# Past keys turned by VectorE in place and scored from 32x32 tiles of TensorE

**Profiler page.** One profiled execution on the slowest core, in us unless ns is written; L12 is line 12 of the kernel. 1 busy time (PEld: TensorE's weight loads), 2 busy tenths in 40 slices (PEclk: granted clock), 3 DMA queues, 4 the chain that ended last, 5 costly groups with the idle time before them and its releaser, 6 DMA issues.

```text
span 692.2 us, 10941 instructions
## 1 busy us (share of the span) xinstructions
PE 609.8 (88%) x3948; PEld 391.7 (57%) x3948; DVE 267.1 (39%) x566; ACT 158.4 (23%) x321; POOL 104.5 (15%) x189
## 2 busy tenths in 40 slices
PE   6999999997997899999999988998998787778684
PEld 5777677454666577765555455665665443444331
DVE  1562259317546566554536641011011000000267
ACT  2001452125244444450000111111111111111122
POOL 6000000012005344400000021121221111111000
PEclk9999999999999999999999899999999999999887
DMA  9530301228106799960698959999999999999583
GB/s 249 200 133 8 121 1 40 112 90 317 66 0 248 274 326 384 392 220 1 246 424 339 407 197 397 419 414 417 415 416 418 418 418 415 416 419 396 207 306 116
DMA packets 57136, 186.93 MB, mean 270 GB/s; under 512 B 10644, under 2 KB 14740, under 8 KB 48387
## 3 DMA queue, kind: packets, MB, share of 16 engines
q1 hardware_dynamic: 43440, 151.44, 56.8%
q0 software_dynamic: 11328, 29.01, 11.5%
q10 hardware_dynamic: 2322, 5.90, 2.1%
HBM read 176.80 MB, written 18.42 MB: 282 GB/s over the span
## 4 chain that ended last, share of the span: by engine, by line
PE 66%; SPq 11%; DMA 8%; DVE 6%; issue 4%; ACT 3%; ACTq 0%; POOLq 0%; DVEq 0%
PE ps L755 12%; PE ps L1080 11%; PE ps L1004 6%; PE ps L1103 6%; PE ps L804 4%; SPq L410 4%; PE ps L769 4%; SPq L406 4%; DMA arena<-in_w_up_e_dram 3%; PE ps L876 3%; DMA arena<-in_cache_k_dram 3%; SPq L407 2%; PE ps L957 2%; PE ps L1030 2%; PE ps L911 2%
## 5 line engine op out<-in xcount | busy, mean ns | idle before, releaser
L1080 PE MATMUL ps<-arena 128*64 128x256 f32 x1088 | 124.2, 384 | 16.6 <-DMA arena<-in_w_up_e_dram 15.8
L1080 PEld LDWEIGHTS ps<-arena 128*64 128x64 f32 x1088 | 88.8, 138 | 56.9 <-DMA arena<-in_w_up_e_dram 18.5
L1801 DVE TENSOR_TENSOR arena<-ps,arena 128x128 f32<-128x128 f32 x34 | 9.9, 292 | 205.8 <-ACT arena L1346 205.8
L755 PE MATMUL ps<-arena 128*128 128x288 f32 x352 | 85.9, 407 | 0.1
L1103 PE MATMUL ps<-arena 128*64 128x512 f32 x272 | 63.8, 610 | 22.9 <-issue 10.2
L755 PEld LDWEIGHTS ps<-arena 128*128 128x128 f32 x352 | 66.7, 190 | 18.8 <-issue 0.5
L1103 PEld LDWEIGHTS ps<-arena 128*64 128x64 f32 x272 | 22.0, 139 | 53.5 <-issue 53.5
L547 POOL DMA_DIRECT2D arena<-in_cache_v_dram x64 | 34.8, 543 | 59.6 <-issue 37.1
L655 POOL DMA_INDIRECT y_rows<-arena x17 | 17.2, 1012 | 173.0 <-ACT arena L1353 156.6
L1004 PE MATMUL ps<-arena 128*128 128x512 f32 x96 | 42.7, 596 | 0.0
L876 PE MATMUL ps<-arena 128*128 128x128 f32 x256 | 36.2, 280 | 3.6 <-ACT arena L1283 2.1
(11 more groups left out here) (322 smaller groups left out, 774.5 us busy)
## 6 DMA issues: line engine op xcount, KB each, us to landing
arena<-in_w_gate_e_dram SPq DMA_DIRECT2D x34, 1024.0 KB, 16.3
arena<-in_w_up_e_dram SPq DMA_DIRECT2D x34, 1024.0 KB, 23.6
arena<-in_w_down_e_dram SPq DMA_DIRECT2D x34, 1024.0 KB, 24.8
arena<-in_cache_k_dram SPq DMA_DIRECT2D x64, 256.0 KB, 7.9
arena<-in_cache_v_dram POOLq DMA_DIRECT2D x64, 256.0 KB, 7.1
arena<-in_w_in_dram SPq DMA_DIRECT2D x4, 2048.0 KB, 8.7
arena<-in_w_out_dram SPq DMA_DIRECT2D x2, 2048.0 KB, 20.1
x_rows<-arena ACTq DMA_DIRECT2D x8, 512.0 KB, 8.8
```

Source lines behind the costliest of these rows:

```text
L755: last = mm(ps[:, b + h, 0:HALF], win[n % 2][:, k, m * P:(m + 1) * P], xT[:, k, h * HALF:(h + 1) * HALF], start=k == 0, stop=k == KD - 1)
L1080: last = mm(ps[fh * 64:fh * 64 + 64, u, 0:256], xTm[:, k, u * CAP:(u + 1) * CAP], gu[:, :, k, fh * P:(fh + 1) * P], start=k == 0, stop=k = ...
```

**Old kernel.**

| What | Before |
|---|---|
| median time | 694.11 us |
| profiled execution, span | 692.2 us |
| TensorE (PE) busy | 609.8 us, 88% |
| VectorE (DVE) busy | 267.1 us, 39% |
| ScalarE (ACT) busy | 158.4 us, 23% |
| key transposes on PE (L876), x256 | 36.2 us busy |
| key copies by DVE (L1568), x32 | 22.1 us busy, 690 ns each |
| key copies by ACT (L1283), x32 | 18.7 us busy, 585 ns each |
| first sample's score matmuls start | 228.25 us |
| last sample's score matmuls end | 299.95 us |

**Task.**

```python
k_past = cache_k[l, page_table].reshape(Bd, past, N_HEADS, 2, QK_DIM)
v_past = cache_v[l, page_table].reshape(Bd, past, N_HEADS, V_DIM)
...
def _attn_sample(q, k_new, v_new, k_past, v_past, lam):
    Sd = q.shape[1]
    P = k_past.shape[1]
    scale = QK_DIM ** -0.5
    s_past = jnp.einsum('bqhmd,bkhmd->bhmqk', q, k_past).astype(F32) * scale
    s_new = jnp.einsum('bqhmd,bkhmd->bhmqk', q, k_new).astype(F32) * scale
    causal = jnp.tril(jnp.ones((Sd, Sd), dtype=bool))
    s_new = jnp.where(causal, s_new, -jnp.inf)
    w = _diff_weights(jnp.concatenate([s_past, s_new], axis=-1), lam)
    return (jnp.einsum('bhqk,bkhv->bqhv', w[..., :P], v_past.astype(F32))
            + jnp.einsum('bhqk,bkhv->bqhv', w[..., P:], v_new.astype(F32)))
```

**Change tried.** VectorE turns each page in place, in 32x32 blocks, in place of TensorE's transposes and both engines' copies. A 32x32 block then has 32 dimensions on partitions and 32 keys in its columns, so the past scores of a head come from matmuls with 32 contraction rows and 32 stationary columns, four of them (c) added up in PSUM. The keys of partitions 32r to 32r+31 (a quarter of the sample's keys, 256 of them) go to PSUM bank r. A sample has 64 such matmuls of 256 columns; in key buffer 1, which lies in two pieces, 128 of 128 columns. In the program the four heads of one quarter stand next to each other. The new tokens' scores are 8 matmuls of 32 columns. The queries have to stand on all four groups of 32 partitions: TensorE replicates them in two of the prompt's steps, ScalarE copies them out, GpSimd puts each sample's into place. Keys get a fourth buffer, ScalarE copies all nine transposed blocks of the exponentials, the load of ln1_g moves behind the samples, and w_out's halves and the last keys are issued in another order. Parts of the diff that only rename, place or drop buffers and waits are left out.

```diff
...
+KBUF = [0, 1, 2, 3, 0, 1, 3, 1]
...
-        kpages = [pages((A_WIN + NPG * W, 8)), pages((A_QZ + NH * SEQ, 4), (A_V1 + NPG * W, 3), (A_BD + W, 1)), pages((A_WIN, 8))]
+        kstarts = [[A_WIN + NPG * W], [A_QZ + NH * SEQ, A_K1], [A_WIN], [A_XL]]
+        kruns = [[area(at, NPG // len(run), W) for at in run] for run in kstarts]
+        kpages = [[run[:, g, :] for run in runs for g in range(NPG // len(runs))] for runs in kruns]
...
+        qrep = area(A_LN, 4, NB * NH * SD)
+        qcur = area(A_BD + W, NH, 4, 32)
...
                     sp.wait_ge(s_pj, 33)
+                elif b == 3:
+                    sp.wait_ge(s_pvp, len(STEPS))
                 else:
-                    sp.wait_ge(s_ktp[1], 4 * (b - 2))
+                    sp.wait_ge(s_sc, last_in_buffer(b) + 1)
                 for g in range(NPG):
-                    sp.dma_start(kpages[b % 3][g], ck[bass.ds(at[g] * PAGE, PAGE), :]).then_inc(s_kin[b % 3], 16)
-
-            for b in range(NB):
+                    sp.dma_start(kpages[KBUF[b]][g], ck[bass.ds(at[g] * PAGE, PAGE), :]).then_inc(s_kin[KBUF[b]][g // 4], 16)
+
+            for b in range(NB - 1):
...
-            sp.wait_ge(s_ktp[1], 4 * (NB - 2))
+            sp.wait_ge(s_sc, 3)
             sp.dma_start(wout[:, 0:KD // 2, :], wo[:, 0:KD // 2, :]).then_inc(s_wo[0], 16)
-            sp.wait_ge(s_ktp[1], 4 * (NB - 1))
+            keys(NB - 1)
+            sp.wait_ge(s_sc, 5)
             sp.dma_start(wout[:, KD // 2:, :], wo[:, KD // 2:, :]).then_inc(s_wo[1], 16)
 
+            sp.wait_ge(s_qc, 2 * NB)
+            sp.dma_start(lng, A["ln1_g"][0:1, :].to_broadcast([P, D])).then_inc(s_lng, 16)
...
-                q.wait_ge(s_sc, b)
-                q.wait_ge(s_cst, 3)
-                g.tensor_copy(qcur, qd[:, b, :, :] if isinstance(b, int) else
-                              arena[:, bass.ds(A_QD + b * (NH * 32), NH * 32)].rearrange("p (h c) -> p h c", h=NH)).then_inc(s_qc, 1)
-
+                if b:
+                    q.wait_ge(s_sc, b)
+                else:
+                    q.wait_ge(s_endc, 3)
+                for m in range(2):
+                    g.tensor_copy(qcur[:, :, 2 * m:2 * m + 2, SD * m:SD * m + SD].rearrange("p h c s -> p c h s"),
+                                  qrep[:, 2 * m:2 * m + 2, b * NH * SD:(b + 1) * NH * SD].rearrange("p c (h s) -> p c h s", s=SD)).then_inc(s_qc, 1)
...
+            def replicas(m):
+
+                pe.wait_ge(s_endc, m + 1)
+                for c in range(2):
+                    at = 64 * m + 32 * c
+                    for r in range(4):
+                        last = mm(ps[32 * r:32 * r + 32, 5, c * 256:(c + 1) * 256], ident[:, at:at + 32], qd[:, :, :, SD * m:SD * m + SD], start=True, stop=True)
+                last.then_inc(s_endp, 1)
...
-            def keys_transpose(b, u, g, first=False):
-                if g == 0:
-                    pe.wait_ge(s_kin[b % 3], 16 * NPG * (b // 3 + 1))
-
-                if not (first and g < 2):
-                    pe.wait_ge(s_ktc[g % 2], 4 * b + g // 2)
-                for h in range(NH):
-                    last = tr(ps[:, 3 + g % 2, h * P:(h + 1) * P], kpages[b % 3][g][:, h * P:(h + 1) * P], ident)
-                last.then_inc(s_ktp[g % 2], 1)
-
             def sample_scores(b):
-                pe.wait_ge(s_qc, b + 1)
-                pe.wait_ge(s_exs, b)
-                pe.wait_ge(s_cst, 3)
-                for c in range(3):
-                    pe.wait_ge(s_ktc[0], 4 * b + (2, 3, 4)[c])
-                    pe.wait_ge(s_ktc[1], 4 * b + (1, 3, 4)[c])
+                if b:
+                    pe.wait_ge(s_exs, b)
+                for c in range(2):
                     for h in range(NH):
-                        last = mm(ps[32 * h:32 * h + 32, c, 0:384], qcur[:, h, :], kT[:, h, c * 384:(c + 1) * 384], start=True, stop=True)
+                        mm(ps[32 * h:32 * h + 32, c, 256:288], qd[:, b, h, :], ktnew[:, h, 32 * c:32 * c + 32], start=True, stop=True)
+                pe.wait_ge(s_qc, 2 * b + 2)
+                pe.wait_ge(s_kt4, 4 * b + 4)
+                runs = kruns[KBUF[b]]
+                n = 256 // len(runs)
+                for c in range(4):
+                    for i, run in enumerate(runs):
+                        for r in range(4):
+                            rows_ = slice(32 * r, 32 * r + 32)
+                            for h in range(NH):
+                                last = mm(ps[32 * h:32 * h + 32, r, i * n:(i + 1) * n], qcur[rows_, h, c, :],
+                                          run[rows_, :, h * P + 32 * c:h * P + 32 * c + 32], start=c == 0 and i == 0, stop=c == 3 and i == len(runs) - 1)
                 last.then_inc(s_sc, 1)
...
-            def sample(b, u, first=False, last=False):
-
-                if not last:
-                    keys_transpose(b + 1, 1 - u, 0)
-                    keys_transpose(b + 1, 1 - u, 1)
+            def sample(b, u, first=False):
+
                 if not first:
                     sample_values(b - 1, 1 - u)
-                if not last:
-                    keys_transpose(b + 1, 1 - u, 2)
-                    keys_transpose(b + 1, 1 - u, 3)
-                probs_transpose(b, u, 0)
-                probs_transpose(b, u, 1)
-                if not last:
-                    for g in range(4, NPG):
-                        keys_transpose(b + 1, 1 - u, g)
-                probs_transpose(b, u, 2)
+                for grp in range(3):
+                    probs_transpose(b, u, grp)
                 if first:
                     o_transpose(pe, NT - 2)
                 else:
                     combine(b - 1, 1 - u)
-                if not last:
-                    sample_scores(b + 1)
-
-            for g in range(NPG):
-                keys_transpose(0, 0, g, True)
+                sample_scores(b + 1)
+
             pe.wait_ge(s_dc, 2)
...
-                for h in range(2):
+                for h in (1, 0):
+                    if h == 0 and half == 0:
+                        pe.wait_ge(s_exs, NB)
...
+            def replicas_out(m):
+                act.wait_ge(s_endp, m + 2)
+                a.copy(qrep[:, 2 * m:2 * m + 2, :].rearrange("p c n -> p (c n)"), ps[:, 5, :]).then_inc(s_endc, 1)
...
-            def keys_out(b, g):
-                act.wait_ge(s_ktp[0], 4 * b + g // 2 + 1)
-
-                act.wait_ge(s_sc, b)
-                a.copy(kT[:, :, g * P:(g + 1) * P], ps[:, 3, :].rearrange("p (h c) -> p h c", h=NH)).then_inc(s_ktc[0], 1)
+                if b:
+                    act.wait_ge(s_pvs, b)
+                k0, k1 = ((0, 4), (4, 8), (8, 9))[grp]
+                a.copy(pT[:, k0:k1, :], ps[:, 5 + grp % 2, 0:(k1 - k0) * P].rearrange("p (k c) -> p k c", c=P)).then_inc(s_pta, 1)
 
             def sample(b, u, last=False):
-                if not last:
-                    keys_out(b + 1, 0)
                 act.wait_ge(s_mxs, b + 1)
-                a.activation(pes[u].rearrange("p (c k) j -> p c (k j)", c=3), ps[:, 0:3, 0:384], ACT.Exp,
+                a.activation(pes[u].rearrange("p k (r c) -> p r k c", r=4), ps[:, 0:4, 0:288].rearrange("p r (k c) -> p r k c", c=32), ACT.Exp,
                              bias=coef[:, u:u + 1], accum_out=coef[:, 2 + u:3 + u]).then_inc(s_exs, 1)
                 if last:
                     gelu()
-                else:
-                    keys_out(b + 1, 2)
-                probs(b, 0)
-                if not last:
-                    keys_out(b + 1, 4)
-                    keys_out(b + 1, 6)
-                probs(b, 2)
-
-            for g in range(0, NPG, 2):
-                keys_out(0, g)
+                for grp in range(3):
+                    probs(b, grp)
...
-            def keys_out(b, g):
-                dve.wait_ge(s_ktp[1], 4 * b + g // 2 + 1)
-                dve.wait_ge(s_sc, b)
-                v.tensor_copy(kT[:, :, g * P:(g + 1) * P], ps[:, 4, :].rearrange("p (h c) -> p h c", h=NH)).then_inc(s_ktc[1], 1)
+            def keys_turn(b, part):
+
+                if part % 2 == 0:
+                    dve.wait_ge(s_kin[KBUF[b]][part // 2], 64 * uses(b))
+                for page in kpages[KBUF[b]][2 * part:2 * part + 2]:
+                    last = v.transpose(page, page)
+                last.then_inc(s_kt4, 1)
...
-                dve.wait_ge(s_cst, 3)
-                new = ps[:, 2, 256:384]
-                v.tensor_tensor(new, new, bigm[:, bass.ds(56 - 8 * b, P)], ALU.add).then_inc(s_msk, 1)
+                new = ps[:, 0:2, 256:288]
+                v.tensor_tensor(new, new, bigm[:, 56 - 8 * b:120 - 8 * b].rearrange("p (r c) -> p r c", c=32), ALU.add).then_inc(s_msk, 1)
                 dve.wait_ge(s_msk, b + 1)
-                dve.wait_ge(s_cst, 3)
-                v.tensor_reduce(coef[:, u:u + 1], ps[:, 0:3, 0:384], AX.XY, ALU.max, negate=True).then_inc(s_mxs, 1)
+                v.tensor_reduce(coef[:, u:u + 1], ps[:, 0:4, 0:288], AX.XY, ALU.max, negate=True).then_inc(s_mxs, 1)
                 if not last:
```

(85 more changed lines are left out.)

**Forecast.** Bounds were the chain of about 8.5 us a sample and, from 272 us, DMA at 10.8 us a sample. Last scores would end near 296 us instead of 299.95, minus 4 us: 690 us, range 682 to 709.

**Outcome.** The edit cost 3.8% of the run time.

With the change the kernel took 720.57 us (median of 4 runs, 718.47 to 725.39); the kernel before, timed beside it, 695.28 us. The ratio is 1.038, with a 95% interval of 1.031 to 1.045: slower by about 25 us. The profiled execution spans 720.4 us against 692.2 us.

A forecast was written before the change was run, and what follows sets the result against it.

The forecast's parts named there:

- the estimate of the scores' time: Past-score matmuls of each sample: 3 us for 64, 5 us in the two-piece buffer, in place of 2.1 us.
- The cycle: Chain from one sample's scores to the next: 5.3 us between scores, about 8.5 us a sample.
- The start: Before sample 0: VectorE turns its keys alone, replicas cost about 1 us, so first scores come 1 to 2 us later.
- DMA: Key loads before 249 us: fourth buffer and earlier waits fill spare DMA room (318 of 389 GB/s), worth at most 8 us.
- the keys would set a bound: From 272 us, full DMA engines: 4.2 MB of keys and values a sample take 10.8 us.
- The other side: Score matmuls: tiles of different rows do not overlap, 64 take 6.8 us, a sample 12 us, total 714 us; slower 0.28.

**Why the prediction was wrong.**

The prediction was 690 us (682 to 709), and the kernel took 720.57 us.

**Main cause of the outcome.** TensorE runs out of instructions. The change turns 32 transposes and 12 score matmuls a sample into 72 or 136 small matmuls, so a sample goes from 278 to 454 instructions of TensorE, and to 710 where the keys lie in two pieces. A float32 matmul is two records in the trace, each with a weight load. TensorE stops at distances of 128 matmul records, which with their weight loads are 256 instructions, and waits until it has the next ones. Such unexplained waits were 0 us among the samples before and are 19.6 us after.

Four numbers carry this. With the same columns, loads and waits, 192 more matmuls cost 13.3 us (710.6 to 723.87 us). With half of the score matmuls replaced by three large ones, so as much work of the array in some 116 instructions fewer a sample, the unexplained waits fell from 13.3 to 1.2 us. Twelve records more ahead of the burst moved the stop in it from behind record 103 to behind record 91. And the kernel before, with its score matmuls cut in four, got such waits too (3.4 us) and took 8.5 us more.

The traces also show how the instructions arrive. A DMA queue that the profile calls q8 instruction moved 18 packets from 226 to 346 us in the changed kernel and 10 in the kernel before, 16 KB each:

```profile
q8 instruction: 18, 0.29, 1.0%
...
q8 instruction: 10, 0.16, 0.6%
```

Each of the eleven stops of the changed kernel ended 1.3 to 1.6 us after such a packet had landed, and each of the 42 stops of the other kernels 1.2 to 1.6 us after one. From stop to stop, 256 instructions took 3.45 to 3.73 us where the DMA engines were nearly idle (share 0.02 to 0.23), 4.83 us at a share of 0.64 and 7.62 us at 1.03. What grows is the time until the packet starts, not its transfer. After the stop that ended at 247.08 us, at a share of 0.02, the next packet started 1.0 us later, at 248.12 us, and took 1.3 us. After the one that ended at 285.60 us, at a share of 1.03, it started 5.0 us later, at 290.62 us, and took 1.1 us; that is the stop of 4.36 us. Where TensorE needs more time for its 256 instructions, as in the kernel before with a packet every 8 to 13 us, no stop is seen.

The stops do not come alone, as the clock falls behind them. These are the stretches from 226 to 330 us, before and after (length, busy times, then granted clock, DMA share, GB/s):

```profile
226.00:330.00 104.00, 99.32 (x1157) 67.17 (x1156) 57.77 (x118) 40.02 (x66) 30.61 (x57) 1.00 0.74 266
...
226.00:330.00 104.00, 72.38 (x2123) 54.26 (x2124) 58.13 (x111) 22.46 (x41) 29.85 (x63) 0.77 0.77 272
```

The 72 records of a sample's values took 2.17 us at a clock of 1.00 and 4.07 us at 0.50 (298.69 us, right behind the two stops of sample 5). From the end of the first scores to the end of the last the changed kernel took 89.5 us, the one before 69.6 us. Of the 19.9 us more, 19.3 are stops. What is left, 70.2 us for seven samples, is as long as before and nearly 11 us over seven cycles of 8.5 us; the low clock lies in these 11 us, but no run takes its share apart.

On this the Trainium skill ("Runtime: NRT & Kernel Launch", Instruction fetch mechanics) says that instructions are refilled in blocks of 16 KiB, 256 instructions. The distance between the stops and the 16 KB of a packet agree. It also says that crossing a block is "mostly hidden"; in the kernel before it was, and in the changed one the measurement differs, as one crossing cost up to 4.36 us.

**The step that failed** is the estimate of the scores' time: "3 us for 64 matmuls, 5 us in the buffer of two pieces". It was worked out from the array's work and the tiles' overlap alone. The 64 matmuls took 2.76 us in samples 2, 3 and 6, but 6.2 us in sample 4, where a stop fell into them, and 4.2 us at the low clock in sample 0. The 128 took 8.1, 11.5 and 7.2 us in samples 1, 5 and 7, and stops fell into the values' matmuls as well (6.1 us). The number of instructions, though it stood in the diff, was not in the sum.

**The cycle.** Scores, mask, maximum, exponential and transposes were put at 8.5 us a sample. For the chain alone that was right: the two cycles of the changed kernel without a stop took 8.6 and 8.8 us, and with half of the score matmuls replaced by three large ones a sample came every 8.05 us. With the stops and the low clock the cycles went up to 17.2 us.

**The start** was put 1 to 2 us later. The first scores began 2.8 us later (231.08 against 228.25) and ended 4.8 us later (235.2 against 230.4). TensorE waited 4.63 us for VectorE and then ran them mostly at 1.2 GHz (granted clock 0.53): 4.16 us, in place of 2.76 us at full clock and of 2.14 us in the kernel before. Clock and wait at the start are a real but small term. With dummy matmuls in that gap the kernel took 719.55 us, 1.0 us less and within the spread of the runs.

**DMA** was to fill the room ahead of 249 us. It got emptier (share 0.51 from 240 to 250 us, before 0.92): from 244 to 251 us almost nothing moved, as the next key load waited for sample 1's scores, which ended at 251.46 us. That the keys would set a bound holds. With three whole buffers and fewer instructions the turning of the last sample's keys waited 13.85 us for their load, and that kernel still took 708.64 us. So taking the stops away did not bring the time back in that arrangement. How much of it the fourth buffer would take away was not tried.

**The other side** as the prediction told it, row tiles that do not overlap (714 us), came nearer to the time than the forecast, but by luck: its mechanism is not there. It gave 64 matmuls 6.8 us, and they took 2.76 us.

What is not settled: the kernel with three whole key buffers in place of four (710.6 us) still trails the one before by 16.5 us. It has 13.3 us of unexplained waits, its first scores end 5.6 us later, and its clock is 0.87 from 226 to 330 us. These overlap with each other and with waits for keys, and no run takes them apart. A time with the stops gone and the keys on time was not measured.

**What to carry to other kernels.**

Count an engine's instructions as well as its work. Small tiles cut the array's time (64 matmuls in 2.76 us), but here two stops 256 instructions apart were never less than 3.45 us apart, 13.5 ns an instruction, and 4.8 to 7.6 us beside busy DMA engines. A stretch of 2.76 us can be free of stops, as a sample's 64 matmuls show, when its instructions are there already; the next block must have time to come. A float32 matmul with its weight loads is four instructions. Waits marked "issue" in the middle of a run of matmuls whose operands are ready, at equal counts, are the sign; they move with the count when instructions are put in ahead of them, and each ends shortly after a packet of the instruction queue. And keep operands in one piece: with only the split of the scores put back, their bursts in samples 1, 5 and 7 grew from 3.8, 4.3 and 2.9 us to 7.7, 9.9 and 7.8 us.

**What was not expected of the hardware.**

Stops of up to 4.36 us in a stretch of TensorE's program without a loop, and an instruction queue whose packets of 16 KB start up to 5 us later when the DMA engines are full.

TensorE's 16 tiles of 32x32 in float32 worked about ten at once, with each row of tiles on a PSUM bank of its own. This is an estimate from rows. Matmuls over the whole array, one after another at full clock, are the comparison:

```profile
328.38 7.13 PE L979 MATMUL ps<-arena 128*128 128x512 f32 x16
```

That is 0.22 us for 256 columns, so 128 such records would take 28.5 us; the 128 records of 64 score matmuls took 2.76 us. The Trainium skill ("TensorEngine Tiling (Array Packing)", Theoretical Speedup) puts the bound at 16 times; these times give about 10.
